# A prompt tile's output products and gate rows, moved behind the sample's routing

**Profiler page.** One profiled execution on the slowest core, in us unless ns is written; L12 is line 12 of the kernel. 1 busy time (PEld: TensorE's weight loads), 2 busy tenths in 40 slices (PEclk: granted clock), 3 DMA queues, 4 the chain that ended last, 5 costly groups with the idle time before them and its releaser, 6 DMA issues.

```text
span 1496.3 us, 25021 instructions
## 1 busy us (share of the span) xinstructions
PE 1415.9 (95%) x11189; PEld 528.2 (35%) x11189; DVE 297.9 (20%) x634; ACT 202.5 (14%) x358; POOL 54.6 (4%) x65
## 2 busy tenths in 40 slices
PE   2899999999649999999999999999999999999996
PEld 0544545566413333333333333333333333333332
DVE  2116044443431111201111010111201111120104
ACT  2253414111201010100101010010100101010001
POOL 2000000000000000000000000000000000000000
PEclk9999999999869999999999999999999999999996
DMA  9533323413639999999999999999999999999971
GB/s 322 214 113 112 120 78 119 148 57 147 275 102 357 403 394 409 397 392 407 399 406 393 408 389 404 404 393 410 396 404 395 401 403 394 409 392 398 415 322 70
DMA packets 98040, 470.32 MB, mean 314 GB/s; under 512 B 4709, under 2 KB 6586, under 8 KB 65242
## 3 DMA queue, kind: packets, MB, share of 16 engines
q1 hardware_dynamic: 92016, 451.46, 75.7%
q0 software_dynamic: 5424, 18.16, 4.3%
q10 hardware_dynamic: 570, 0.27, 0.1%
HBM read 456.83 MB, written 13.04 MB: 314 GB/s over the span
## 4 chain that ended last, share of the span: by engine, by line
PE 93%; DMA 3%; DVE 2%; ACT 1%; issue 0%; SPq 0%; DVEq 0%; POOL 0%
PE psum L891 44%; PE psum L916 15%; PE psum L599 9%; PE psum L926 7%; PE psum L789 5%; DMA ring<-in_ada_w_dram 3%; PE psum L653 2%; PE psum L905 2%; PE psum L580 1%; PE psum L985 1%; PE psum L870 1%; PE psum L817 1%; PE psum L812 1%; PE psum L763 1%; PE psum L767 1%; PE psum L655 0%
## 5 line engine op out<-in xcount | busy, mean ns | idle before, releaser
L891 PE MATMUL psum<-ring,both 128*32 128x512 f32 x6144 | 667.2, 594 | 2.2 <-DVE both L1500 2.2
L891 PEld LDWEIGHTS psum<-ring,both 128*32 128x32 f32 x6144 | 197.7, 110 | 456.5 <-issue 456.5
L916 PE MATMUL psum<-ring,both 128*32 128x512 f32 x2048 | 232.2, 594 | 0.0
L1522 DVE TENSOR_TENSOR both<-both,psum 128x512 f32<-128x512 f32 x48 | 33.0, 689 | 616.6 <-PE psum L891 616.6
L1191 ACT ACTIVATE both<-psum 128x512 f32<-128x512 f32 x48 | 28.7, 597 | 862.7 <-PE psum L891 862.7
L599 PE MATMUL psum<-ring,feat 128*128 128x512 f32 x320 | 138.3, 593 | 0.0
L926 PE MATMUL psum<-ring,both 128*32 128x512 f32 x1024 | 121.6, 592 | 0.0
L916 PEld LDWEIGHTS psum<-ring,both 128*32 128x32 f32 x2048 | 63.3, 110 | 138.2 <-issue 136.9
L599 PEld LDWEIGHTS psum<-ring,feat 128*128 128x128 f32 x320 | 60.5, 190 | 76.4 <-issue 76.3
L789 PE MATMUL psum<-ring,both 128*128 128x512 f32 x160 | 70.8, 595 | 0.0
L926 PEld LDWEIGHTS psum<-ring,both 128*32 128x32 f32 x1024 | 33.3, 110 | 76.6 <-issue 76.6
(11 more groups left out here) (197 smaller groups left out, 664.8 us busy)
## 6 DMA issues: line engine op xcount, KB each, us to landing
ring<-in_exp_w_dram SPq DMA_DIRECT2D x192, 2048.0 KB, 11.8
ring<-in_ada_w_dram SPq DMA_DIRECT2D x12, 2048.0 KB, 12.3
ring<-in_w_in_dram SPq DMA_DIRECT2D x5, 2048.0 KB, 13.4
ring<-in_w_out_dram SPq DMA_DIRECT2D x2, 2048.0 KB, 14.9
acc_dram<-x POOLq DMA_DIRECT2D x5, 512.0 KB, 2.9
xn_dram<-feat POOLq DMA_DIRECT2D x5, 512.0 KB, 2.9
x<-acc_dram SPq DMA_DIRECT2D x5, 512.0 KB, 13.5
out_dram<-ring SPq DMA_DIRECT2D x5, 512.0 KB, 2.7
```

Of the source, the lines that this page charges most:

```text
L891: mm = nc.tensor.matmul(role_bank(role)[i * PART:(i + 1) * PART, :], xe[:, kt, part * PART:(part + 1) * PART], w[:, kt % 2, f4 * 512:(f4 + ...
L916: m0 = nc.tensor.matmul(role_bank("Y_0")[at:at + PART, :], h[:, ft, part * PART:(part + 1) * PART], w[:, f, half * 512:(half + 1) * 512], ...
L1522: role_stored(nc.vector.tensor_tensor(h_rows[:, r, :], silu_h[:, r % 2, :], role_bank(f"R3_{r}"), ALU.mult), f"R3_{r}")
```

**Timings so far.**

| | us |
|---|---|
| median of 3 runs | 1503.38 (1500.02 to 1508.82) |
| the profiled execution, its own time | 1498.84 |
| its span | 1496.3 |
| TensorE busy (share of the span) | 1415.9 (95%) |
| VectorE busy | 297.9 (20%) |
| ScalarE busy | 202.5 (14%) |
| mean granted TensorE clock | 0.973 of full |
| HBM traffic over the span | 314 GB/s |

**Task.**

```python
x = x + gate1 * jnp.matmul(jnp.concatenate([o, s], axis=-1), w_out)
h2 = rmsnorm(x, norm2_w) * (1.0 + scale2) + shift2
x = x + gate2 * ec_moe(h2, router_w, w1, w3, w2)

def ec_moe(x, router_w, w1, w3, w2):          # for sample and prompt apart
    probs = jax.nn.softmax(jnp.matmul(xf, router_w), axis=-1)
    cap = EC_CAPACITY_FACTOR * N // N_EXPERTS  # 64 of the sample, 16 of the prompt
    gates, idx = lax.top_k(probs.T, cap)       # each of 16 experts picks its tokens
    xe = xf[idx]
    h = jax.nn.silu(jnp.einsum('ecd,edf->ecf', xe, w1)) * jnp.einsum('ecd,edf->ecf', xe, w3)
    ye = jnp.einsum('ecf,efd->ecd', h, w2) * gates[..., None]
    return jnp.zeros_like(xf).at[idx.reshape(-1)].add(ye.reshape(-1, D))
```

**Change tried.** The pipeline over the tiles now ends one step after the attention of the last tile. The prompt's head norm, its turn, both halves of its output products, the second gate rows and the prompt's own logits stand behind the logits of the sample. The softmax and the top-k are split into a sample part and a prompt part, and VectorE's steps for the prompt are put between rounds of the sample's top-k. The bias of the router (shift2 times the router's weights) is made in one job for both kinds of token and added when the logits are stored; before, each tile's logits had eight products of their own for it.

```diff
@@ -192,6 +194,7 @@
+        bias_rows = sb("bias_rows", 2 * EXPERTS)[:].rearrange("p (w e) -> p w e", w=2)
@@ -808,18 +811,25 @@
                 wait_bank_free(pe, n)
-                for kt in range(KT):
-                    nc.tensor.matmul(bank(n)[:, 0:EXPERTS], mod[:, SHIFT2 + kt, w:w + 1].to_broadcast([P, P]), router[:, kt, :],
-                                     start=(kt == 0), stop=False)
                 wait_stored(pe, JOB["hT", t, 0])
                 wait_stored(pe, JOB["hT", t, 1])
                 for kt in range(KT):
                     mm = nc.tensor.matmul(bank(n)[:, 0:EXPERTS], h2T[:, kt, :], router_amp[:, w, kt, :],
-                                          start=False, stop=(kt == KT - 1))
+                                          start=(kt == 0), stop=(kt == KT - 1))
                 filled(mm, n)
 
 
-            for t in range(TILES + 3):
+            def route_bias():
+
+                n = JOB["bias",]
+                wait_bank_free(pe, n)
+                for w in range(2):
+                    for kt in range(KT):
+                        mm = nc.tensor.matmul(bank(n)[:, w * EXPERTS:(w + 1) * EXPERTS], mod[:, SHIFT2 + kt, w:w + 1].to_broadcast([P, P]),
+                                              router[:, kt, :], start=(kt == 0), stop=(kt == KT - 1))
+                filled(mm, n)
+
+            for t in range(TILES + 1):
                 if t < TILES:
                     attention(t)
...
-                if 1 <= t <= TILES:
+                if 1 <= t <= ST:
                     gla_out(t - 1)
                 if t == 1:
                     pe.wait_ge(mod_summed, 6)
                     gate_rows("g1", GATE1)
-                if 2 <= t < TILES + 2:
+                if t == 2:
+                    pe.wait_ge(mod_summed, 8)
+                    pe.wait_ge(router_loaded, 16)
+                    route_bias()
+                if t >= 2:
                     mix_out(t - 2, 0)
-                if 1 <= t <= TILES:
+                if 1 <= t <= ST:
                     mix_turn(t - 1)
-                if t == TILES + 2:
-                    pe.wait_ge(mod_summed, 12)
-                    gate_rows("g2", GATE2)
                 if t >= 3:
                     route_turn(t - 3)
-                if 2 <= t < TILES + 2:
+                if t >= 2:
                     mix_out(t - 2, 1)
                 if t == 3:
                     pe.wait_ge(router_amp_ready, 1)
                 if t >= 3:
                     route(t - 3)
+            gla_out(ST)
+            route_turn(ST - 1)
+            route(ST - 1)
+            mix_turn(ST)
+            mix_out(ST, 0)
             pe.wait_ge(probs_ready, 1)
             n = JOB["pS",]
             wait_bank_free(pe, n)
             for t in range(ST):
                 mm = nc.tensor.transpose(bank(n)[0:EXPERTS, t * P:(t + 1) * P], probs[:, t, 0:EXPERTS], ident)
             filled(mm, n)
+            mix_out(ST, 1)
+            pe.wait_ge(mod_summed, 12)
+            gate_rows("g2", GATE2)
+            route_turn(ST)
+            route(ST)
+            pe.wait_ge(probs_ready, 2)
             n = JOB["pP",]
             wait_bank_free(pe, n)
             filled(nc.tensor.transpose(bank(n)[0:EXPERTS, 0:P], probs[:, ST, 0:EXPERTS], ident), n)
@@ -1136,38 +1158,49 @@
...
+            for t in range(TILES + 1):
+                if 1 <= t <= ST:
+                    o_store(t - 1)
...
                     mix_store(t - 1)
-                if t == TILES + 2:
-
...
                 if t >= 3:
...
-                if 2 <= t < TILES + 2:
+                    h2_store(t - 3)
+                if t >= 2:
                     norm2(t - 2)
+            o_store(ST)
+            h2_store(ST - 1)
+            mix_store(ST)
             act.wait_ge(max_ready, 1)
-            nc.scalar.activation(logits, logits, ACT.Exp).then_inc(exp_ready, 1)
+            nc.scalar.activation(logits[:, 0:ST], logits[:, 0:ST], ACT.Exp).then_inc(exp_ready, 1)
+            norm2(ST)
+            for qd, dst, rows in ((0, gate2_0, slice(0, CAP_S)), (1, gate2_1, slice(0, P)),
+                                  (2, gate2_0, slice(CAP_S, CAP_S + PART)), (3, gate2_0, slice(CAP_S + PART, P))):
...
+            h2_store(ST)
+            act.wait_ge(max_ready, 2)
+            nc.scalar.activation(logits[:, ST:TILES], logits[:, ST:TILES], ACT.Exp).then_inc(exp_ready, 1)
@@ -1426,9 +1459,9 @@
             def store_logits(t):
                 n = JOB["logit", t]
                 wait_filled(dve, n)
-                stored(nc.vector.tensor_copy(logits[:, t, :], bank(n)[:, 0:EXPERTS]), n)
+                stored(nc.vector.tensor_tensor(logits[:, t, :], bank(n)[:, 0:EXPERTS], bias_rows[:, 0 if t < ST else 1, :], ALU.add), n)
+
+            for t in range(TILES + 1):
@@ -1436,42 +1469,75 @@
                 if t == 1:
                     store_mod(11, 12)
                     second_amps()
-                if 1 <= t <= TILES:
+                if 1 <= t <= ST:
                     head_norm(t - 1)
                 if t == 2:
                     for qd in range(4):
                         wait_stored(dve, JOB["g1", qd])
-                if 2 <= t < TILES + 2:
+                    n = JOB["bias",]
+                    wait_filled(dve, n)
+                    stored(nc.vector.tensor_copy(bias_rows, bank(n)[:, 0:2 * EXPERTS].rearrange("p (w e) -> p w e", w=2)), n)
+                    wait_stored(dve, n)
...
-            wait_stored(dve, JOB["logit", TILES - 1])
-            link(nc.vector.tensor_reduce(stats[:, 112:117], logits, AX_X, ALU.max))
-            nc.vector.tensor_tensor(logits, logits, stats[:, 112:117, None].to_broadcast([P, TILES, EXPERTS]), ALU.subtract)\
-                .then_inc(max_ready, 1)
-            dve.wait_ge(exp_ready, 1)
-            link(nc.vector.tensor_reduce(stats[:, 120:125], logits, AX_X, ALU.add))
-            link(nc.vector.reciprocal(stats[:, 125:130], stats[:, 120:125]))
-            nc.vector.tensor_tensor(probs[:, :, 0:EXPERTS], logits, stats[:, 125:130, None].to_broadcast([P, TILES, EXPERTS]), ALU.mult)\
-                .then_inc(probs_ready, 1)
-
-            link(nc.vector.memset(top_rows, 0.0))
-            for name, lo, hi, first, rounds in (("pP", SAMPLE, TOK, CAP_S, CAP_P // 8), ("pS", 0, SAMPLE, 0, CAP_S // 8)):
+            def softmax(lo, hi):
+
+                n = hi - lo
+                part = logits[:, lo:hi]
+                top = stats[:, 112 + lo:112 + hi]
+                link(nc.vector.tensor_reduce(top, part, AX_X, ALU.max))
+                nc.vector.tensor_tensor(part, part, top[:, :, None].to_broadcast([P, n, EXPERTS]), ALU.subtract).then_inc(max_ready, 1)
+                dve.wait_ge(exp_ready, 1 if lo == 0 else 2)
+                total = stats[:, 120 + lo:120 + hi]
+                link(nc.vector.tensor_reduce(total, part, AX_X, ALU.add))
+                link(nc.vector.reciprocal(total, total))
+                nc.vector.tensor_tensor(probs[:, lo:hi, 0:EXPERTS], part, total[:, :, None].to_broadcast([P, n, EXPERTS]), ALU.mult)\
+                    .then_inc(probs_ready, 1)
+
+            def top_start(name, work):
                 n = JOB[name,]
                 wait_filled(dve, n)
-                work = top_work[:, lo:hi]
-                stored(nc.vector.tensor_copy(work, bank(n)[0:EXPERTS, 0:hi - lo]), n)
+                stored(nc.vector.tensor_copy(work, bank(n)[0:EXPERTS, 0:work.shape[1]]), n)
                 wait_stored(dve, n)
-                for r in range(rounds):
-                    eight = slice(first + 8 * r, first + 8 * r + 8)
-                    link(nc.vector.max(top_val[:, eight], work))
-                    nc.vector.max_index(top_at[:, eight], top_val[:, eight], work)
-                    link(nc.vector.match_replace(out=work, in_to_replace=top_val[:, eight], in_values=work, imm_value=-1.0))
+
+            def top_round(work, r):
+
+                eight = slice(8 * r, 8 * r + 8)
+                link(nc.vector.max(top_val[:, eight], work))
+                nc.vector.max_index(top_at[:, eight], top_val[:, eight], work)
+                link(nc.vector.match_replace(out=work, in_to_replace=top_val[:, eight], in_values=work, imm_value=-1.0))
+
+            work_s, work_p = top_work[:, 0:SAMPLE], top_work[:, SAMPLE:TOK]
+            rounds_s, rounds_p = CAP_S // 8, CAP_P // 8
+            head_norm(ST)
+            store_route(ST - 1)
+            store_logits(ST - 1)
+            wait_stored(dve, JOB["logit", ST - 1])
+            softmax(0, ST)
+            residual(ST, 0)
+            top_start("pS", work_s)
+            link(nc.vector.memset(top_rows, 0.0))
+            for r in range(2):
+                top_round(work_s, r)
+            residual(ST, 1)
+            for r in range(2, 5):
+                top_round(work_s, r)
+            store_route(ST)
+            for r in range(5, rounds_s):
+                top_round(work_s, r)
+            store_logits(ST)
+            wait_stored(dve, JOB["logit", ST])
```

(53 more changed lines are left out.)

**Forecast.** Ahead of the experts TensorE bounds the kernel until the last logits, then VectorE with the top-k, ending at 419.4 us instead of 422.7; with 2 us possible for the clock, a gain of about 2.5 us: 1500.5 us, 1495 to 1506.

**Effect.** Run time stayed within half a per cent, down by 0.47%.

| | before | after |
|---|---|---|
| median, ten executions each | 1503.43 us (1499.07 to 1508.82) | 1493.93 us (1493.69 to 1497.66) |
| ratio of the times | | 0.9953, 95% interval 0.9936 to 0.9970 |
| the profiled execution, its own time | 1498.84 us | 1494.86 us |
| its span | 1496.3 us | 1493.0 us |
| end of the top-k (start of the copy behind it) | 422.72 us | 419.55 us |

The kernel is faster by 0.47%; the two medians alone stand at 0.9937 to one another, which is inside the interval. In a second comparison the ratio was 0.9921 (0.9903 to 0.9938), with medians of 1492.91 and 1505.20 us. The kernel after gave nearly the same median both times; that of the kernel before moved (1503.43 and 1505.20 us, and 1501.05 in a third comparison), and its executions spread more.

What follows compares the result with a forecast made beforehand.

Steps and rivals of the forecast that it cites:

- a gain of about 2.5 us: Whole kernel, through an earlier end of the top-k: 1 to 4 us left, a gain of about 2.5 us, or 0.2%.
- mostly balanced before tile 3: Router's bias products on TensorE: 1.9 us a group, from five groups to two, mostly balanced before tile 3.
- My own sum for the new order: From tile 3's products (start about 350 us) through the prompt's first product (end 387) to the top-k's end at 419.4.
- The end of the top-k: On VectorE, ahead of the experts: at 419.4 us, where it was at 422.7 before.
- The products of tile 3: TensorE, without the prompt's attention products ahead: start at about 350 us instead of 353.6, end at about 367.
- The wait for the stores behind the head norm: Turned tile 3 waits behind the prompt's head norm, which ends 4.2 us after its products; last sample logits at about 377.5.
- The first prompt product: TensorE, behind the prompt's turn and stores, which reach 380 us: ends at 387, and may cost 2 us more.
- The chain of VectorE behind it: From the prompt's first product on: residual, eight rounds, second residual with norm, waits and prompt's tail, 32.4 us, ending at 419.4.
- The clock's fall: TensorE behind small products and idle time from 365 to 380 us: the first prompt product may cost 2 us more.
- hides two prompt products of 7 us each: Under the sample's eight top-k rounds of 17.2 us; in return VectorE gets the prompt's residual and logits in between.
- A small term: In VectorE's chain behind the prompt's first product: waits for product and table loads, 2 us.
- The way to a slower kernel: Both prompt products at half clock, VectorE waiting for each: 14 us more less the gain, near 1511 us; slower had 0.07.

**Why the prediction missed on the size.**

The forecast was 1500.5 us, 1495 to 1506. It came from a gain of about 2.5 us that was put down to the move of the prompt's products. The kernel took 1493.93 us beside 1503.43, a ratio of 0.9953 (0.9936 to 0.9970), and a second comparison gave 0.9921, with medians of 1492.91 and 1505.20 us. The median lies just below the stated range; by the ratio the gain is 0.47%, still within the 0.5% that had a chance of 0.80, where about 0.2% was forecast.

The main cause of the measured gain is the router's bias, not the move. With the bias made once and all else in the old order the kernel took 1492.24 us, 0.9939 of the kernel before, and the top-k ended at 415.15 us. With the move alone it took 1499.87 us, a ratio of 0.9989 whose interval (0.9974 to 1.0003) holds no change, and the top-k ended at 423.16 us.

- **The bias was mis-sized; this is the step that failed.** I said that the five groups of 1.9 us which become two are "mostly balanced before tile 3". That holds up to the output products of tile 3, with two groups ahead of them before and one job of two after. The groups of tile 2, tile 3 and the prompt come behind them, and in the old order these three leave TensorE's path to the last logits, 5.6 us. My own sum for the new order already ran without the group of tile 2 (from 350 to about 367 us it holds two halves of a product, a turn and one set of logits), so what that saves was put down to the move. And the groups take something with them that I left out. In all three profiles of kernels with a bias group per tile the clock falls to half right behind tile 0's logits (0.60, 0.52 and 0.69 in stretches between 322 and 328 us); in the five profiles of kernels without it, it stays at 1.00 behind those of tiles 0 and 1. The new job is not free of it: in two of the five the clock is at 0.61 and 0.63 from 288 to 292 us, right behind the job, which costs 1.7 us. By lengths from the first gate rows to the end of the top-k the bias change alone is worth 6.7 us against the profile of the kernel before (148.5 to 141.9) and 12.7 us against a second profile of it (154.6).
- **The profile I started from lay below the median.** I worked the 2.5 us out on a profiled execution of 1498.84 us and took them off a median of 1503.38 us. A second profile of the kernel before had one more stretch at half clock, from 348 to 358 us, and a span of 1500.1 us; its ten spans reach 1506.8. In the five profiles with the bias change neither of these stretches is left. So the profiles differ by 3.3 us in span, the medians by 9.5. Only two executions of the kernel before have a trace, so how the rest of that difference is split over its executions is worked out from spans and clocks, and not shown.
- **The end of the top-k was right in this execution, by luck: the terms that were off cancel.** I had it at 419.4 us; it came at 419.55 and, in a second profile, at 419.11. The products of tile 3 were to start at 350 us and started at 348.13, as the half-clock stretch behind tile 0's logits was gone; the last sample logits then took 1.7 us more than at full clock and ended at 377.12, where I had 377.5. The wait for the stores behind the head norm was forecast at about 4 us and measured at 3.91. The first prompt product was to end at 387 and perhaps 2 us more for the clock; it ended at 389.7. The chain of VectorE behind it was to take 32.4 us and took 29.9 (389.67 to 419.55), as the prompt's own tail from its logits on took 4.1 us and not 6.5 (415.41 to 419.55).
- **The clock's fall was foreseen and is larger than I put it.** 10.04 us instead of 7.0 for the product, 3.57 instead of 1.85 for the logits and 1.95 instead of 1.0 for the turn are 5.7 us on the chain, where I had 2. Of TensorE's clock the Trainium skill says, in "TensorE: Matmul & The Clock Gate", section "What's actually happening", that it has a slow and a full level, 1.2 and 2.4 GHz, set by how busy the engine has been recently. The trace of the kernel after agrees: its granted clock is 1.00 of full speed from 276 to 364 us and 0.50 from 372 to 380 us.
- **What the move gives back.** I said that the move hides two prompt products of 7 us each under the sample's rounds. It hides one, and the second gate rows, 3.8 us; my own sum had the first product ahead of the rounds, and so has the trace. The sample's probabilities are ready at 381.82 us, but their turn stands behind the first product on TensorE, and the residual of that product stands ahead of the rounds on VectorE. VectorE waits 7.89 us, and the first round starts at 392.26 us. An order with the turn and the first rounds ahead of that product was not run, so what it is worth is open. In return TensorE waits 3.9 us, the clock takes 5.7 us, and VectorE has the prompt's first residual ahead of the rounds and its second residual, norm and store between them. By the lengths, the whole change ends 3.3 us later than the bias change alone (145.2 and 141.9); the medians, 1493.93 or 1492.91 against 1492.24 us, show no gain of the move on top of the bias change and no loss clear of the noise. The profile of the bias change was the fastest of its six executions, so its length may be on the short side. That the wait is a loss shows in the trace: with tile 3 stored ahead of the prompt's head norm the first prompt product started 3.1 us earlier and the top-k ended 4.5 us earlier, counted from a turn at the same time. The kernel took 1490.95 us beside 1492.91, four executions each with ranges that overlap, so the whole time does not show it clear of the noise.
- **A small term was as forecast.** ScalarE's tables for exp and square root now change between the sample's and the prompt's part. The Trainium skill, "ScalarE: Activation LUTs", section "What ACT_TABLE_LOAD costs", puts the load itself at 1283 ns, and the four around the change take 1.28 us each in this trace. Most hide; the one ahead of the prompt's norm makes VectorE wait 1.16 us instead of 0.27. With the 0.55 us for the second product that is 1.7 us, where the forecast had 2 for both.
- **The way to a slower kernel** needed both prompt products at half clock. Only the first lost time; the second took 7.03 us. The 1511 us that I gave for it does not follow from its terms either: 14 us less a gain of 2.5, on the median of 1503.38, is 1514.9.

**What to carry to other kernels.**

Where work leaves a stretch in which TensorE has only small products, look at the clock behind it too: narrow products that are repeated per tile can cost more than their own time. Hiding work of one engine under another's chain must be summed with the waits that the new order makes; here a store placed behind the prompt's head norm made TensorE wait 3.9 us, and with it placed ahead the top-k ended 4.5 us earlier. Before a forecast is added to a median, ask how far its profile lies from that median: the times of this kernel spread by 9 us, and its first profile showed one stretch at half clock where the second had two.

**What the runs showed of the hardware.**

A TensorE that the profile shows as busy all the time need not have its full clock. In the second profile of the kernel before it is busy for all of the 10 us from 348 to 358 us and has 0.51 of the clock, behind 32 products of 16 columns (345.39 to 349.5) and among products of 128 columns. It does not come each time: in the first profile of the same kernel the clock is 1.00 behind the same 32 products, and behind those of tile 0 it fell in both. With 16 such products at these two places, in the five profiles with the bias made once, it stays at 1.00. The 32 products of the one bias job are also followed by a fall in some executions: the first output product behind them took 8.81 us in the kernel with eight more products in TensorE's wait ahead of the last sample logits, with a granted clock of 0.61 from 288 to 292 us, and again 8.81 with tile 3 stored first, at 0.63; it took 7.11 in the other three.
